# A transformer block with routed experts on one core: q and k projected without the shift, modulation pages read in parts, transfers reordered, norm and shift moved into the expert blocks

### Which function is being tuned?

```python
mod = silu(c) @ w_ada + b_ada                     # 6 rows of 1024
sh1, sc1, gt1, sh2, sc2, gt2 = split(mod, 6)

h = rmsnorm(x, g_pre_mix) * (1 + sc1) + sh1
q, k, v, u, vv = split(h @ w_in)                  # 512 columns each
y_a = chunk_attention(q, k, v, rel_bias)          # each 64-frame chunk, causal band
y_b = spatial_gating(gelu(u), gelu(vv), ...)
g_a, g_b = split(sigmoid(h @ w_gate + b_gate))
merged = g_a * (y_a @ w_branch_a) + g_b * (y_b @ w_branch_b)
x = x + gt1 * rmsnorm(merged @ w_out, g_post_mix)

h = rmsnorm(x, g_pre_ffn) * (1 + sc2) + sh2
top_v, top_i = top_k(h @ w_router + b_router, 4); gates = softmax(top_v)
# for every expert e, over the tokens that chose it:
gu = h[tok] @ w_gate_up[e] + b_gate_up[e]         # 1024 x 2048 weights
glu, lin = min(gu[:, :1024], 7), clip(gu[:, 1024:], -7, 7)
y[tok] += gate * ((glu * sigmoid(1.702 * glu) * (lin + 1)) @ w_down[e] + b_down[e])
x = x + gt2 * rmsnorm(y, g_post_ffn)
```

### Which lines change?

- The pages' order is new (k right behind q), x is loaded first, and six pages land in two or three parts with a semaphore each. The reciprocal of x's norm is taken before the first modulation rows, and TensorE has more dummy products ahead of the scale's column sums.
- q and k are both projected without the shift. The shift's eight column sums are issued one by one between k's last products; ScalarE copies them, and VectorE then makes correction rows from q's and from k's weights. hT with the shift is needed only at v.
- `b_down` is loaded after the first expert pages instead of before `w_out`; the first gate-up page waits for the page that lay in its place, not for the last gate page; the down half `dhi` of expert 0 is issued ahead of expert 1's `dlo`.
- h of the experts is only x1 * scale. The norm is multiplied into the selection matrix, and the shift is added by VectorE when the turned rows are copied out of PSUM, where ScalarE copied them before. The order of columns in the router's transposes and weights follows the layout of the shift's columns.

```diff
-PAGES = [("dve", "ada", 1, 0), ("dve", "ada", 1, 1), ("pe", "q", 0, 0), ("dve", "ada", 0, 0), ("dve", "ada", 0, 1)]
-PAGES += [("pe", "k", 0, 0), ("pe", "v", 0, 0), ("dve", "ada", 2, 0), ("pe", "vv", 0, 0), ("dve", "ada", 2, 1)]
+PAGES = [("dve", "ada", 1, 0), ("dve", "ada", 1, 1), ("pe", "q", 0, 0), ("pe", "k", 0, 0), ("dve", "ada", 0, 0)]
+PAGES += [("dve", "ada", 0, 1), ("pe", "v", 0, 0), ("pe", "vv", 0, 0), ("dve", "ada", 2, 0), ("dve", "ada", 2, 1)]
...
+HALVES, TAIL = ((0, 2), (2, 4)), ((0, 2), (2, 3), (3, 4))
+PARTS = {0: HALVES, 1: TAIL, 2: ((0, 4), (4, 8)), 3: ((0, 4), (4, 8)), 4: HALVES, 5: TAIL}
...
+        def rows_landed(eng, n, k):
+
+            cuts = PARTS.get(n, ((0, KD),))
+            i = [i for i, (lo, hi) in enumerate(cuts) if lo <= k < hi][0]
+            if i < len(cuts) - 1:
+                eng.wait_ge(s_part_in[n][i], 16)
+            else:
+                page_landed(eng, n)
...
-                if n == 1:
                     sp.dma_start(x_sb, x_v).then_inc(s_x, 16)
...
+                    sp.dma_start(wr.rearrange("p (g r) e -> p g (r e)", r=2),
+                                 w_router[0].rearrange("(g p r) e -> p g (r e)", p=P, r=2)).then_inc(s_wr, 16)
...
-                if n == page_of("wo", 0):
-                    sp.wait_ge(s_zero, 2)
-                    for j in range(2):
-                        sp.dma_start(y_sb[j * TB:j * TB + NEXP, :],
-                                     b_down[0][:, j * 512:(j + 1) * 512]).then_inc(s_bd, 16)
...
-                if n - RING == page_of("q"):
-                    sp.wait_ge(s_qfix, 1)
+                if n - RING in (page_of("q"), page_of("k")):
+                    sp.wait_ge(s_qfix, n - RING - page_of("q") + 1)
                 src = page_src(n)
-                if n == page_of("ada", 1, 1):
-                    sp.dma_start(page(n)[:, 0:2 * D].rearrange("p (k n) -> p k n", k=2),
-                                 src[:, 0:2, :]).then_inc(s_split, 16)
-                    sp.dma_start(page(n)[:, 2 * D:4 * D].rearrange("p (k n) -> p k n", k=2),
-                                 src[:, 2:4, :]).then_inc(s_page[n], 16)
-                    continue
-                if n == page_of("q"):
-                    for half, signal in enumerate((s_qsplit, s_page[n])):
-                        cols = slice(half * TOK, (half + 1) * TOK)
-                        sp.dma_start(page(n).rearrange("p (k n) -> p k n", k=KD)[:, :, cols],
-                                     src[:, :, cols]).then_inc(signal, 16)
+                if n in PARTS:
+                    cols = D if PAGES[n][1] == "ada" else AW
+                    for (lo, hi), signal in zip(PARTS[n], s_part_in[n] + [s_page[n % RING]]):
+                        sp.dma_start(page(n % RING)[:, lo * cols:hi * cols].rearrange("p (k n) -> p k n", k=hi - lo),
+                                     src[:, lo:hi, :]).then_inc(signal, 16)
...
-            page_free(sp, page_of("gate", 3))
+            page_free(sp, page_of("ada", 5, 1))
             load_gu(0, 0, 0)
             sp.wait_ge(s_pv, KA)
             load_gu(1, 1, 2)
+            sp.wait_ge(s_zero, 2)
+            for j in range(2):
+                sp.dma_start(y_sb[j * TB:j * TB + NEXP, :],
+                             b_down[0][:, j * 512:(j + 1) * 512]).then_inc(s_bd, 16)
...
+            sp.wait_ge(s_ug, 2 * TT)
+            sp.wait_ge(s_hm, 2 * TT)
+            sp.wait_ge(s_lg, TT)
+            for r in range(2):
+                load_dhi(sp, 0, r)
             sp.wait_ge(s_spill, 16 * TT)
             sp.wait_ge(s_x1p, 2 * TT)
             sp.wait_ge(s_sqx, 2 * TT)
-            sp.wait_ge(s_hm, 2 * TT)
             load_dlo(1, 1)
-            sp.wait_ge(s_h2, 2 * TT)
-            sp.wait_ge(s_lg, TT)
-            for r in range(2):
-                load_dhi(sp, 0, r)
...
-                for half in range(2):
-                    cols = slice(half * 512, half * 512 + 512)
-                    pool.wait_ge(s_hr, 2 * t + half + 1)
-                    g.tensor_tensor(h_sb[:, t, cols], h_sb[:, t, cols], shift[:, cols], ALU.add).then_inc(s_h2, 1)
...
+            evac(heads(kT, 0), ACT.Copy)
+            act.wait_ge(s_proj, bank + 1)
+            a.copy(mix_shift, pp[:, bank % 4, 0:KD]).then_inc(s_projev, 1)
+            bank += 1
+            act.wait_ge(s_projev, bank)
+            act.wait_ge(s_proj, bank + 1)
             for k in (0, 1, 2, 3, 6, 7):
-                act.wait_ge(s_mixcol, 3 if k < KD // 2 else 4)
                 a.activation(hT[:, k, :], xT_bank(k), ACT.Identity, scale=mix_scale[:, k:k + 1],
                              bias=mix_shift[:, k:k + 1]).then_inc(s_hTa, 1)
-            for b in range(2):
-                evac(heads(kT, b), ACT.Copy)
+            evac(heads(kT, 1), ACT.Copy)
...
-                act.wait_ge(s_r2, t + 1)
-                for half in range(2):
-                    act.wait_ge(s_hm, 2 * t + half + 1)
-                    cols = slice(half * 512, half * 512 + 512)
-                    a.activation(h_sb[:, t, cols], h_sb[:, t, cols], ACT.Copy,
-                                 scale=rstd[:, 6 + t:7 + t]).then_inc(s_hr, 1)
...
-                    act.wait_ge(s_turn, it)
-                    a.copy(hgT[:, 0:w], pp[:, TURN, 0:w]).then_inc(s_turned, 1)
...
+            dve.wait_ge(s_ssx, 1)
+            v.reciprocal(rstd[:, 0:2], rms[:, 0:2]).then_inc(s_xr, 1)
...
-                    dve.wait_ge(s_ssx, 1)
-                    v.reciprocal(rstd[:, 0:2], rms[:, 0:2]).then_inc(s_xr, 1)
-                if k == 2:
-                    page_landed(dve, last)
-                for c_half in range(2):
-                    cols = slice(c_half * 512, c_half * 512 + 512)
+                rows_landed(dve, last, k)
+                for cols, signal in (((slice(0, D), None),) if k < 3 else
+                                     ((slice(0, 512), s_acc), (slice(512, D), s_dve_page))):
                     ins = v.scalar_tensor_tensor(out=acc[:, 1, cols], in0=page_k(last, k)[:, cols],
                                                  scalar=c_act[:, 4 + k:5 + k], in1=acc[:, 1, cols],
                                                  op0=ALU.mult, op1=ALU.add)
                     if k < 3:
                         link(ins)
-                    elif c_half == 0:
-                        ins.then_inc(s_acc, 1)
                     else:
-                        ins.then_inc(s_dve_page, 1)
+                        ins.then_inc(signal, 1)
...
-            for c_half in range(2):
-                ks = slice(4 * c_half, 4 * c_half + 4)
-                dve.wait_ge(s_adasum, c_half + 1)
-                v.tensor_copy(mix_shift[:, ks], pp[:, 3 - c_half, 0:4]).then_inc(s_mixcol, 1)
-            dve.wait_ge(s_mixcol, 4)
+            dve.wait_ge(s_projev, 4)
+
+            def shift_rows(name, at, ks):
+
+                grid = acc[:, 1, at:at + AW]
+                for k in ks:
+                    w_k = page_k(page_of(name), k)
+                    if k == 0:
+                        ins = v.tensor_scalar(grid, w_k, mix_shift[:, k:k + 1], None, ALU.mult)
+                    else:
+                        ins = v.scalar_tensor_tensor(out=grid, in0=w_k, scalar=mix_shift[:, k:k + 1], in1=grid,
+                                                     op0=ALU.mult, op1=ALU.add)
+                    if k < KD - 1:
+                        link(ins)
+                    else:
+                        ins.then_inc(s_qfix, 1)
+
+            shift_rows("q", 0, range(KD))
+            dve.wait_ge(s_proj, 5)
             for k in (4, 5):
                 v.tensor_scalar(hT[:, k, :], xT_bank(k), mix_scale[:, k:k + 1], mix_shift[:, k:k + 1],
                                 ALU.mult, ALU.add).then_inc(s_hTv, 1)
-
-
-            for k in range(KD):
-                w_q = page_k(page_of("q"), k)
-                if k == 0:
-                    ins = v.tensor_scalar(acc[:, 1, 0:AW], w_q, mix_shift[:, k:k + 1], None, ALU.mult)
-                else:
-                    ins = v.scalar_tensor_tensor(out=acc[:, 1, 0:AW], in0=w_q, scalar=mix_shift[:, k:k + 1],
-                                                 in1=acc[:, 1, 0:AW], op0=ALU.mult, op1=ALU.add)
-                if k < KD - 1:
-                    link(ins)
-            ins.then_inc(s_qfix, 1)
+            shift_rows("k", AW, range(KD))
...
+                dve.wait_ge(s_turn, it)
+                shifts = shift_col.rearrange("p (j i a) -> p i j a", i=w // P, a=1).to_broadcast([P, w // P, P // m, m])
+                v.tensor_tensor(hgT[:, 0:w].rearrange("p (i j a) -> p i j a", i=w // P, a=m),
+                                pp[:, TURN, 0:w].rearrange("p (i j a) -> p i j a", i=w // P, a=m), shifts,
+                                ALU.add).then_inc(s_turned, 1)
...
-                    ins = v.tensor_scalar(sel[:, t, :], places, rank[:, t, e], None, ALU.is_equal)
+                    ins = v.tensor_scalar(sel[:, t, :], places, rank[:, t, e], rstd[:, 6 + t:7 + t], ALU.is_equal,
```

(157 more changed lines are left out.)

2 lines of the change are left out of this document (removed).

### What did one profiled run look like?

How to read it: one execution, slowest core, us unless ns; L and a number is a source line. 1 busy time by engine, 2 the same in 40 slices (tenths; PEclk the granted TensorE clock), 3 DMA queues, 4 the chain that set the end, 5 groups by cost and what they waited for, 6 DMA issues and landing times.

```text
span 1176.7 us, 21858 instructions
## 1 busy us (share of the span) xinstructions
PE 1036.8 (88%) x8299; PEld 502.3 (43%) x8301; DVE 294.9 (25%) x813; ACT 179.9 (15%) x453; POOL 31.3 (3%) x54
## 2 busy tenths in 40 slices
PE   4999999977788999899989998999899889696986
PEld 3847887433342333334333433343334333332333
DVE  4637664241111122111211221122112211111112
ACT  3213340221101111101110111011111111010012
POOL 1001002110000000000000000000000000000000
PEclk9999999978888999999999999999999989898888
DMA  9899925989999999989999999999999999999995
GB/s 350 316 383 383 356 103 226 424 352 424 424 425 424 420 425 426 422 364 410 426 425 426 422 427 426 425 425 426 426 425 426 426 425 425 427 424 425 426 427 235
DMA packets 61484, 464.91 MB, mean 395 GB/s; under 512 B 5900, under 2 KB 10060, under 8 KB 28568
## 3 DMA queue, kind: packets, MB, share of 16 engines
q1 hardware_dynamic: 52096, 399.55, 82.4%
q10 hardware_dynamic: 9032, 64.01, 13.1%
q0 software_dynamic: 336, 1.07, 0.3%
HBM read 462.50 MB, written 2.11 MB: 395 GB/s over the span
## 4 chain that ended last, share of the span: by engine, by line
PE 63%; DMA 25%; DVE 3%; issue 3%; ACT 2%; SPq 2%; ACTq 2%; POOL 0%; DVEq 0%
PE pp L1541 23%; DMA bgu<-in_b_gate_up_dram 13%; PE pp L1572 11%; DMA arena<-in_w_down_dram 11%; PE pp L1327 5%; PE pp L1505 4%; PE pp L1249 4%; PE pp L1340 2%; PE pp L1259 2%; PE po L1402 2%; PE pp L1514 2%; PE po L1486 2%; PE pp L1520 1%; ACT work L712 1%; DMA arena<-in_w_ada_dram 1%
## 5 line engine op out<-in xcount | busy, mean ns | idle before, releaser
L1541 PE MATMUL pp<-arena,work 128*32 128x256 f32 (+1 forms) x3840 | 397.1, 470 | 40.9 <-ACT work L712 40.9
L1541 PEld LDWEIGHTS pp<-arena,work 128*32 128x32 f32 (+1 forms) x3840 | 170.0, 124 | 252.4 <-issue 151.6
L1572 PE MATMUL pp<-arena,work 128*32 128x256 f32 (+1 forms) x1920 | 192.0, 436 | 20.9 <-DMA arena<-in_w_down_dram 13.6
L1093 DVE TENSOR_SCALAR work<-pp 128x128 f32<-128x128 f32 (+1 forms) x74 | 25.0, 338 | 449.8 <-PE pp L1541 449.8
L1572 PEld LDWEIGHTS pp<-arena,work 128*32 128x32 f32 (+1 forms) x1920 | 76.7, 116 | 118.3 <-issue 80.4
L1505 PE MATMUL pp<-h_sb,work 128*32 128x256 f32 (+1 forms) x480 | 68.8, 493 | 39.8 <-DMA bgu<-in_b_gate_up_dram 21.3
L715 ACT ACTIVATE work<-work 128x128 f32<-128x128 f32 (+1 forms) x74 | 25.9, 350 | 426.0 <-DVE work L1093 426.0
L1486 PE MATMUL po<-work 64*128 64x512 f32 x304 | 75.5, 615 | 1.2 <-ACT work L731 1.2
L1087 DVE COPY work<-pp 128x256 f32<-128x256 f32 (+1 forms) x37 | 19.5, 526 | 203.7 <-PE pp L1505 203.7
L1505 PEld LDWEIGHTS pp<-h_sb,work 128*32 128x32 f32 (+1 forms) x480 | 22.4, 125 | 81.5 <-issue 47.8
L1327 PE MATMUL pp<-arena 128*128 128x256 f32 x256 | 57.1, 382 | 0.0
(11 more groups left out here) (224 smaller groups left out, 605.2 us busy)
## 6 DMA issues: line engine op xcount, KB each, us to landing
arena<-in_w_gate_up_dram SPq DMA_DIRECT2D x128, 2048.0 KB, 31.5
arena<-in_w_down_dram SPq DMA_DIRECT2D x32, 2048.0 KB, 34.5
arena<-in_w_down_dram ACTq DMA_DIRECT2D x60, 1024.0 KB, 12.4
arena<-in_w_ada_dram SPq DMA_DIRECT2D x11, 2048.0 KB, 14.4
arena<-in_w_in_dram SPq DMA_DIRECT2D x4, 2048.0 KB, 19.4
arena<-in_w_gate_dram SPq DMA_DIRECT2D x4, 2048.0 KB, 13.9
arena<-in_w_out_dram SPq DMA_DIRECT2D x2, 2048.0 KB, 10.4
arena<-in_w_down_dram SPq DMA_DIRECT2D x4, 1024.0 KB, 16.0
```

The lines of the kernel that those rows point to most:

```text
L1541: mm = t_.matmul(pp[j * m:(j + 1) * m, UP[hh], 0:w].rearrange("p (s f) -> p s f", s=2), hgT[:, at:at + m], gu_w[slot][:, k, :, r * PAIR:(r ...
L1572: mm = t_.matmul(pp[j * m:(j + 1) * m, UP[0], 0:w], actT[:, at:at + m], wd[:, j * w:(j + 1) * w], start=(n == 0), stop=(n == KD - 1))
```

### What were the times without the change?

| | |
|---|---|
| time, median of 3 runs | 1178.1 us (1177.92 to 1179.97) |
| profiled execution: its time / its span | 1178.92 / 1176.7 us |
| TensorE busy | 1036.8 us (88%) |
| VectorE / ScalarE / GpSimd busy | 294.9 / 179.9 / 31.3 us |
| moved by DMA | 464.91 MB, mean 395 GB/s |
| granted TensorE clock, mean | 0.948 |

### Faster or slower?

New time over old: 1.0067, so slower.

The changed kernel takes 1187.1 us (median of 6 runs, 1183.21 to 1188.25) against 1178.12 us (6 runs); the ratio is 1.0067, with a 95% interval of 1.0048 to 1.0087. It is slower by about 8 to 9 us, where 8 us less was forecast. The profiled execution has a span of 1186.1 us against 1176.7.

What follows compares the result with a forecast made beforehand. The prediction took the weights' transfer to bound the expert loop and TensorE's chain the stage before it. It summed 3.8 + 4.5 - 0.3 = 8.0 us gained, so 1170.1 us, range 1165.5 to 1174.5.

Steps and rivals of the forecast that it cites:

- 3.8 us gained ahead of v: From the start through q and k: q's earlier start and the removed pause before k, together about 3.8 us.
- a gap filled at the router: At 240 to 250 us: dhi issued ahead of the wait for x1's spill and a shorter norm chain, gain 4.5 us.
- 0.3 us lost in the blocks: Expert blocks: turned rows copied with an addition on VectorE cost 0.3 us in all, as TensorE bounds these blocks.
- TensorE's products alone set the pace from 25 to 235 us: Before the expert stream, about 25 to 235 us: TensorE's chain sets when pages come free.
- q's start: Start of the kernel: q's products begin near 23 instead of 25.64 us, 2.7 us less.
- the pause ahead of k: Between q's and k's products: 1.9 us of shift sums and copies go, four more column products give back about 0.8.
- `b_down`'s wait: Before the loop: the 34.6 us wait for its place goes, counted as nothing because the arena is full either way.
- The shorter norm chain: At the router: it starts the first block some 2 us sooner, so freed pages feed the queue in time.
- the loop moves with the transfers alone: Expert loop from 235 us on: bound by the weights' transfer at 420 to 427 GB/s in nearly every slice.
- The strongest rival: Expert blocks: VectorE's added step, 0.2 us in 37 blocks, plus a stall at v, gives 1181 us; chance of slower 0.03.

Runs made afterwards that it cites:

- the start alone: Kernel before with x first, the reciprocal ahead of the modulation rows, scale, shift and q pages in parts, more dummy products; 1178.41 us against 1178.56.
- both losses taken away: Changed kernel with other places for six pages, turned rows copied by ScalarE and no shift added to the experts' rows; 1175.67 us, ratio 0.9975 to before.

### Why was the prediction wrong?

The forecast was 1170.1 us, by 3.8 us gained ahead of v, 4.5 us from a gap filled at the router, and 0.3 us lost in the blocks. The kernel took 1187.1 against 1178.1 us. Main cause, worth 8.3 us by the medians: the pages of the mixer and the modulation come late, because SyncE, which issues them in a fixed order, waits for the correction rows of q and k. A second cause, worth 3 to 5 us where it was measured by itself, is the copy of the turned rows on VectorE. With both taken away, and the shift of the experts' rows left out, the kernel was 2 to 3 us faster than before.

- **That TensorE's products alone set the pace from 25 to 235 us was false.** In the kernel before, the transfers ran at 309 to 409 GB/s in every 5 us from 50 to 110 us, and VectorE had finished modulation row 3 at 98.5 us, only 2 us before TensorE asked for its sum at 100.5. The stage was nearly bound by transfers as well, and I did not look at where in it the pages landed. By the diff, q's place in the ring is refilled only after q's correction, and k's after k's. Both corrections moved behind the column sums among k's last products, so SyncE's next page was issued at 56.1 us instead of 48.6. SyncE's wait for corrections grew from 12.0 to 27.8 us. Its loads are issued in a fixed order, so the places of the shift's pages, empty since about 42 us, helped nobody. The transfers stood still from 45 to 56 us, row 3 came 7.2 us later (its first product on VectorE at 94.22 instead of 86.98 us), and TensorE, which had been 3.3 us ahead at v, waited 1.7 us for row 2, 0.9 for weights and 4.4 for row 3. With other places for six pages, and the same work on every engine, the hole was gone and the kernel took 1178.8 us.
- **The last wait cost clearly more than its 4.4 us.** Behind it the granted clock was 0.50 for 10 us. The four column sums there took 3.80 us, against 1.73 in the kernel before, and the first 32 gate products 8.39, against 7.10. The Trainium skill says in "TensorE: Matmul & The Clock Gate", section "HAM oscillation — how this bites in real kernels", that waits for data between bursts of products put TensorE back to its lower clock. By that, the trace agrees, though this wait was for VectorE's rows: 0.98 from 100 to 105 us, in which the wait begins, and 0.50 after it.
- **q's start was right, the gain at the pause ahead of k was not.** q started at 22.3 us (forecast 23), 3.3 us earlier. The pause of 1.9 us between q and k was to go for 0.8 us of added column products, a gain of 1.1. But from q's start to v's it took 30.91 us after the change and 30.94 before: the shift's sums among k's products, in eight pieces, cost what the pause had cost. And the start alone, on the kernel before, gave no difference (0.9998, 0.998 to 1.0017): in its profile k's products start 2.3 us earlier and the first block's 1.9, within the spread of the runs.
- **The gap at the router was counted as 4.5 us to be gained, and gave none.** All eleven pages are full before the first block gives one back, so an earlier load only moves the pause: after the change 8.2 us of transfer were lost between 235 and 265 us. With both losses taken away the pause reappeared at 250 to 255 us (143 GB/s, 3.3 us lost), and the kernel was 2.9 us faster than before by the ratio (0.9975, 0.996 to 0.9989) and 2.2 by the medians, close to what its first block had gained (248.2 against 251.4 us). I had used that very argument for `b_down`'s wait, and not for the down weights. The shorter norm chain gave 0.7 us instead of 2: the first products came 17.5 us after the last product of w_out instead of 18.2.
- **The blocks were charged 0.3 us; moving the copy alone cost 4.6 us** (1.0039, 1.0026 to 1.0052). The copy itself is hardly longer on VectorE (in the profiles 0.44 against 0.38 us for 256 columns). Before, ScalarE made it late, behind its issue of the next down weights, and TensorE stood 2.1 us there and 2.5 us at the down weights. With VectorE's prompt copy it came sooner to the down weights, which came no sooner, and stood up to 4.2 us there in one piece. Then the granted clock fell again inside the next block of 64 tokens, and its products took 14.82 instead of 13.12 us. That is shown in four of eight such blocks with the copy moved, in four, four and three of eight in the three other profiles with VectorE's copy and the same block sizes, and in none of 24 in three profiles with ScalarE's.
- **That the loop moves with the transfers alone was the wrong premise behind it.** By the page of before, the chain runs through these blocks' products (23% of the span) and through down weights (11%), whose second half is issued only when the output of the expert before is done. That the new slices with 399 to 409 GB/s in the loop after the change are where TensorE gave pages back late is my reading of them.

The strongest rival that I named, 1181 us, had the added copy on every block's chain by its length. The blocks did lose, but not by its length: the traces point to the clock, which falls after a longer single wait. That the clock's fall explains the whole 4.6 us is argued, not shown: four blocks at 1.7 us are 6.8 us of TensorE's time, and how much of that reaches the end was not measured by itself. The profiles speak for the copy as a cause, and less clearly for the clock as its means. From the first block's products to the end, three kernels with ScalarE's copy take 925.1 to 925.3 us, and three with VectorE's 928.1 to 929.9. But the changed kernel, with VectorE's copy and four slow blocks, takes 925.9, and TensorE's busy time in that stretch is 810.4 us there, 811.4 before and 816.3 with the copy alone moved. So in the changed kernel's own profile the second cause hardly shows: of the 9.4 us between its span and the span of before, 8.8 are there when the first block's products start. With the hole taken away these start 11.2 us sooner, and 2.2 of them are lost again in the loop. Why the loop after the hole is the shorter one stays open. Not measured were `b_down`'s move, the norm in the selection alone, and the shift's column sums issued together.

### What carries over to other kernels?

Before moving work that reads a ring's page, ask what the next load in the fixed order waits for, and how long the places behind it stand empty; the slack of the last page's consumer (here 2 us) is the bound of what may slip. A transfer that is issued earlier gains only if a place is free for what follows it. And when a wait of TensorE gets shorter, the time can turn up in its next wait and make one long pause of it: compare the longest waits and the granted clock behind them, not the sums.

### What the hardware did that I had not expected

The granted clock fell a second time, to 0.50 from about 623 to 626 us, when TensorE had come back to 1.00 and stood only 0.79 us for the copy of the turned rows; before the change a pause of 0.68 us at the same place left it at 1.00. The two differ in what went ahead: a wait of 3.9 us for down weights there, of 2.5 us here. Which of the two differences matters, no run separates. And making the corrections of q and k from other rows, with as many instructions, took the kernel to 1198.1 us, since tokens went to other experts: an experiment upstream of a router has to keep the router's result.
